# Seven modulation products moved from the last quarter of an input product into the gate product behind it

**Trace summary.** One profiled execution on the slowest core, in us unless ns is written; L12 is line 12 of the kernel. 1 busy time (PEld: TensorE's weight loads), 2 busy tenths in 40 slices (PEclk: granted clock), 3 DMA queues, 4 the chain that ended last, 5 costly groups with the idle time before them and its releaser, 6 DMA issues.

```text
span 2928.3 us, 37048 instructions
## 1 busy us (share of the span) xinstructions
PE 2837.2 (97%) x14688; PEld 2450.9 (84%) x14688; DVE 1894.9 (65%) x2395; ACT 1442.9 (49%) x2035; POOL 38.8 (1%) x48
## 2 busy tenths in 40 slices
PE   5998998999999999999999999999999999999998
PEld 4887787898889888888888888898888888888887
DVE  7898998779855567665445554545676654456554
ACT  4436544565546554644334444455546443344443
POOL 0000000000000000000000000000000000000000
PEclk9999999999999999999999999999999999999999
DMA  9996687767755555556665566555455566555664
GB/s 383 332 339 240 209 334 301 273 195 264 243 173 173 163 157 164 174 191 193 194 193 188 187 194 194 180 180 158 160 165 177 189 192 194 193 184 191 210 193 138
DMA packets 173883, 611.89 MB, mean 209 GB/s; under 512 B 19680, under 2 KB 19952, under 8 KB 173072
## 3 DMA queue, kind: packets, MB, share of 16 engines
q1 hardware_dynamic: 170912, 600.42, 61.7%
q0 software_dynamic: 1824, 6.61, 0.8%
q10 hardware_dynamic: 976, 2.51, 0.3%
HBM read 607.34 MB, written 2.11 MB: 208 GB/s over the span
## 4 chain that ended last, share of the span: by engine, by line
PE 87%; DVE 5%; DMA 3%; ACT 3%; issue 1%; SPq 0%; POOL 0%; POOLq 0%; ACTq 0%; DVEq 0%
PE ps L1965 19%; PE ps L1968 19%; PE ps L1972 19%; PE ps L1984 16%; PE ps L1994 8%; PE ps L1911 2%; DVE w_lo L1234 1%; PE ps L2188 1%; DVE raw L1367 1%; DMA raw<-in_w_ina 1%; PE ps L2167 1%; ACT w_hi L872 1%; DMA raw<-in_w_modT 1%; DMA raw<-in_w_in 0%; DMA raw<-in_w_inb 0%
## 5 line engine op out<-in xcount | busy, mean ns | idle before, releaser
L1234 DVE TENSOR_TENSOR w_lo<-raw,w_hi 128x1024 fp32r<-128x1024 f32 (+4 forms) x988 | 1150.8, 1176 | 869.8 <-ACT w_hi L872 866.7
L872 ACT ACTIVATE w_hi<-raw 128x1024 fp32r<-128x1024 f32 (+4 forms) x988 | 994.9, 1018 | 1186.1 <-PE ps L1972 649.8
L1965 PE MATMUL ps<-w_hi,hT_both 128*128 128x512 f32 (+3 forms) x1824 | 481.0, 385 | 23.0 <-DVE proj L1341 13.3
L1984 PE MATMUL ps<-hT_both,w_hi 128*128 128x512 f32 x2048 | 490.3, 391 | 0.9 <-DVE u L1315 0.9
L1968 PE MATMUL ps<-w_lo,hT_both 128*128 128x512 f32 (+3 forms) x1824 | 463.2, 376 | 0.6 <-DVE w_lo L1234 0.6
L1972 PE MATMUL ps<-w_hi,hT_both 128*128 128x512 f32 (+3 forms) x1824 | 460.2, 374 | 0.0
L1984 PEld LDWEIGHTS ps<-hT_both,w_hi 128*128 128x128 f32 x2048 | 376.3, 188 | 73.9 <-DVE u L1315 1.3
L1965 PEld LDWEIGHTS ps<-w_hi,hT_both 128*128 128x128 f32 x1824 | 328.4, 190 | 71.3 <-DVE proj L1341 17.8
L1968 PEld LDWEIGHTS ps<-w_lo,hT_both 128*128 128x128 f32 x1824 | 340.7, 189 | 50.4 <-DVE w_lo L1234 1.5
L1972 PEld LDWEIGHTS ps<-w_hi,hT_both 128*128 128x128 f32 x1824 | 339.6, 189 | 48.2
L1965 PE MATMUL ps<-w_hi,uT_hi 128*128 128x512 f32 x1024 | 275.2, 390 | 0.0
(11 more groups left out here) (255 smaller groups left out, 1563.3 us busy)
## 6 DMA issues: line engine op xcount, KB each, us to landing
raw<-in_w_up SPq DMA_DIRECT2D x256, 512.0 KB, 4.1
raw<-in_w_down SPq DMA_DIRECT2D x256, 512.0 KB, 4.3
raw<-in_w_modT SPq DMA_DIRECT2D x192, 512.0 KB, 5.5
raw<-in_w_rest SPq DMA_DIRECT2D x80, 456.0 KB, 3.5
raw<-in_w_z SPq DMA_DIRECT2D x64, 512.0 KB, 4.7
raw<-in_w_out SPq DMA_DIRECT2D x64, 512.0 KB, 4.4
raw<-in_w_rest SPq DMA_DIRECT2D x48, 344.0 KB, 3.5
raw<-in_w_oa SPq DMA_DIRECT2D x32, 512.0 KB, 3.4
```

Of the source, the lines that this page charges most:

```text
L872: act.activation(hi_blocks(L % SPLIT_SLOTS, c, w), blocks(raw, G % RAW_SLOTS, c, w), ACT.Copy).then_inc(S.hi_ready, 1)
L1234: dve.tensor_tensor(blocks(w_lo, r, c, w), blocks(raw, r, c, w), hi_blocks(s, c, w).bitcast(F32), ALU.subtract).then_inc(S.group_read, 1)
L1965: pe.matmul(o, rows(hi, c, t), wh[:, c], start=start and c == 0, stop=False)
L1984: pe.matmul(ps[:, bank(job, i, f)], wh[:, c, f * P:(f + 1) * P], hT_both[:, k0 + c].rearrange("p a n -> p (a n)"), start=k0 + c == 0, stop ...
```

**Starting point.**

| | before |
|---|---|
| time, median of 3 | 2931.69 us |
| profiled execution: its own time | 2930.15 us |
| profiled execution: its span | 2928.3 us |
| TensorE busy | 2837.2 us (97%) |
| VectorE busy | 1894.9 us (65%) |
| ScalarE busy | 1442.9 us (49%) |
| mean granted TensorE clock | 0.993 |
| chain that ended last | PE 87%, DVE 5%, DMA 3%, ACT 3% |

**Computes.**

```python
def hybrid_layer(x, c, ...):
    mod = jax.nn.silu(c) @ w_mod + b_mod              # one row of c: 3 x 2048 values
    shift, scale, gate = jnp.split(mod, 3, axis=-1)
    h = rms_norm(x, g_pre) * (1.0 + scale[:, None, :]) + shift[:, None, :]
    proj = h @ w_in                                   # 2048 -> 5648, z is the last 2048
    a_q, a_k, a_v, s_u, s_v, c_q, c_k, c_v, c_g, z = jnp.split(proj, offsets, axis=-1)
    # y_a: sliding-window attention, y_b: spatial gating, y_c: gated linear attention
    y = jnp.concatenate([y_a, y_b, y_c], axis=-1) * jax.nn.silu(z)
    out = y @ w_out
    return x + gate[:, None, :] * rms_norm(out, g_post)
```

**Patch.** The last quarter gets 7 blocks in its 16 steps instead of 14. The gate product gets 27 instead of 20 in its steps 2 to 13; its first two steps keep one each, its steps 14 to 30 keep six. `pace(total, steps)` spreads `total` blocks evenly over `steps` steps. The order of the blocks and their sum stay the same.

```diff
         parts = [(product(f"in{'abcd'[q]}0", hT, lhs0=q * QC, evac="dve" if q else "act", pinned=True),
-                  pace(16, 13) if q < QUARTERS - 1 else pace(14, 16)) for q in range(QUARTERS)]
-        parts += [(product("z0", hT), [1, 1] + pace(20, 12) + pace(6, 17)),
+                  pace(16, 13) if q < QUARTERS - 1 else pace(7, 16)) for q in range(QUARTERS)]
+        parts += [(product("z0", hT), [1, 1] + pace(27, 12) + pace(6, 17)),
                   (product("out0", hT, evac="dve", tail=1), pace(32, 30))]
```

**Outcome.** The kernel needs nearly the same time, 0.48% more.

| | before | after |
|---|---|---|
| time, median | 2931.61 us (6 runs, 2926.83 to 2934.83) | 2945.44 us (6 runs, 2942.00 to 2947.75) |
| ratio to before | | 1.0048, 95% interval 1.0037 to 1.0058 |
| profiled execution: its own time, span | 2930.15, 2928.3 us | 2946.80, 2944.9 us |
| TensorE busy | 2837.2 us | 2846.3 us |
| VectorE busy | 1894.9 us | 1895.9 us |

The medians are 13.8 us apart, and the kernel is slower by 0.48% by the ratio of the runs. The work is the same (VectorE's busy time differs by 1.0 us), so the time went into waits and a lower clock. The stage shows up when the traces are lined up on three instructions that every version has: the last but one step of quarter c (its transposes are done there), the first group of `z0`, and the spatial gating's product L2202, which TensorE reaches after step 13 of `z0`.

A forecast was written before the change was run, and what follows sets the result against it. It took TensorE's chain of waits, with stalls ending on VectorE, to bound the kernel. Gain 6.5 us and loss 6 us summed to -0.5 us, rounded to 2931.0 us, range 2925.0 to 2937.0 us.

The forecast's parts named there:

- What the last quarter gives back: Last quarter: seven products, 8.0 us of VectorE time, leave; both TensorE stalls go, gain 6 to 7 us, 6.5 taken.
- two stalls of 1.88 us and 2.30 us: Last quarter: TensorE idle twice until VectorE's running sum at L1341 came; both stalls were expected to go.
- up to 3 us of slow matmuls: Last quarter, behind the two stalls: estimated from an excess of 0.8 us for four matmuls after the second stall.
- The granted clock of 0.97: Last quarter: clock read for the stretch taken to hold the second stall, supporting up to 3 us of slow matmuls.
- What VectorE's moved time costs: Gate product, steps 2 to 13: 8.0 us return, 2 to 3 us absorbed; loss 6 us with slower matmuls.
- 1 us of slower matmuls: Gate product, steps 2 to 13: some slower matmuls after longer stalls, 1 us of the loss.
- the sum: Whole kernel: gain 6.5 us in the last quarter, loss 6 us in the gate product, together -0.5 us.
- What the loads cost: Gate product, steps 2 to 13: late gate weights from fuller raw slots, named only in the sentence on the slower side.
- the sentence on the slower side: Gate product: ten slots fill, nothing absorbed, clock lowered; loss 10 us against gain 6.5, 2935.2 us; slower by over 0.2%: 0.14.

**Why the prediction was wrong.**

The prediction was no change, 2931.0 us, 2925.0 to 2937.0 us; the kernel took 2945.44 us, against 2931.61 us before. The main cause is the ring of ten weight slots. With the seven blocks added, steps 2 to 13 of the gate product have 3.25 loads each in place of 2.67, and for six of the groups 8 to 15 the load of gate weights must wait until TensorE has finished the group three back, where it had waited for the group four back. With the seven loads alone and hardly any work on them the kernel took 2942.13 us, 17.2 us more than with the blocks left out (2924.91 us).

- **What the last quarter gives back.** It forecast 6 to 7 us, from two stalls of 1.88 us and 2.30 us, both of which were to go, and up to 3 us of slow matmuls behind them. The quarter became 6.1 us shorter: 2.8 us of idle time and 3.3 us of slow matmuls. The size held, but not in every part: a stall of 1.36 us stayed where the one of 2.30 us had been. The granted clock of 0.97 that it read for the stretch from 212 to 238 us isn't that of the second stall, which ended at 210.47 us; from 190 to 212 us, where both stalls lie, it was 0.88. In the whole time, with the blocks left out altogether, only 4.8 us arrived (2929.74 to 2924.91 us).
- **What VectorE's moved time costs.** It forecast 5 to 6 us of delay and 1 us of slower matmuls, from 8.0 us of work in a stretch where VectorE was nearly full. With the seven products run on data already there, and no loads, the cost was 6.9 us in the time and 4.6 us in the trace of this stretch. This step held: the wait for the attention's scores in step 5 grew from 2.01 us to 4.27 us because two extra products stand ahead of the score instruction, as it said. With these two steps alone at work the kernel took 2931.82 us, 1.0007 of before (0.9998 to 1.0017): 2.1 us more than the 2929.74 us beside it, where the sum had 0.5 us less, the gain 1.7 us too high and the cost 0.9 us too low. That isn't where the 13.8 us come from.
- **What the loads cost: the step that failed.** The sum held no term for them. They stood only in the sentence on the slower side ("three loads a step and more fill the ten raw slots, so that gate weights land late as well"), which had the right mechanism, and the lowered clock with it, but gave 10 us to all of the loss, work and loads together, and slower about one chance in seven. All of the loss was 22.8 us in the trace, from the first group of the gate product to the spatial gating's product, and 20.5 us in the time against the run without the blocks. Three things made it that large. The distance of the slots is a count that the plan gives before any run: 10 / 2.67 = 3.75 steps before, 10 / 3.25 = 3.08 after. ScalarE was ready for four of the gate groups 1.4 to 4.1 us before TensorE had finished the group three back, so that the whole transfer of 3.5 to 4.1 us, too, was a wait. The late weights stop more than their own product: ScalarE splits them in order with its other work, so that it waited 34.4 us for gate weights where it had waited 6.6 us, and the probabilities that TensorE needed were copied behind them. And the stops were dear twice: the granted clock from 280 to 320 us was 0.74, between its two levels, where it had been 1.00, and the first four gate matmuls behind six of the stalls took 2.05 or 2.06 us where four took 1.17 us at the upper level. Of the 22.8 us some 12.3 us are slower matmuls and 10.5 us idle time of TensorE.
- **Bytes or places.** Cutting the seven loads to a sixteenth of their size left the time at 2944.23 us, the median of four runs from 2940.63 to 2946.84 us, so the bytes account for a few us at most. DMA share was 0.54 from 280 to 320 us, lower than before (0.75). A reader who looks at the bandwidth alone finds room there, and there was.
- **Loads as such or loads a step.** With the seven blocks in steps 14 to 30 of the gate product, at under two loads a step, the same stretch took 80.39 us (79.53 us before) and the whole kernel 2931.67 us, 1.0003 of before. It is the crowding of steps 2 to 13 that costs, not seven more loads in the gate product.

The Trainium skill says on the page DMA: Bandwidth & Descriptors, in the section Anatomy of one DMA — SWDGE (gpsimd) path, that DMA engines don't wait on semaphores themselves and that any such wait is made on the issuing sequencer, before the transfer is handed out. The trace, where SyncE issues the loads, agrees: four loads are issued 0.02 us after the matmul that frees the slot, with the whole transfer of 3.53 to 4.09 us still to come. On the page TensorE: Matmul & The Clock Gate, section HAM oscillation — how this bites in real kernels, the skill tells of a kernel whose bursts of matmuls are parted by waits for DMA, so that the bursts start at the lower clock. The trace has this pattern behind the idle time of 4.31 us that a late load made: the granted clock from 310 to 315 us was 0.50, the lower level, and four matmuls at 313.21 us took 2.05 us. It has it behind another cause as well: after the 4.27 us in which TensorE waited for VectorE's score instruction the clock from 253 to 258 us was 0.50 too.

What stays open: an eleventh slot was not tried. The count of places is shown by removing loads, by shrinking them and by moving them to where they cost no place, not by adding a slot. Each kernel has one trace, and the kernels with the loads alone and with the small loads have four runs each.

**What to carry to other kernels.**

Where several streams share one ring of buffers, work out for the important stream how many of its own steps the ring reaches back (slots divided by loads a step), and compare that with how far ahead its first reader runs plus one transfer. Adding small or cheap items to the ring costs this distance whatever their size, and when it falls under that bound the cost is a round trip every few steps (here every second one), not the items' own time. A stretch in which an engine got more work and shows a lower busy share points to such a wait elsewhere. And an engine that looks full is not the whole price: here its 8 us of moved work cost 6.9 us, the places of that work in the ring 17.2 us.

**What was not expected of the hardware.**

The size of a load hardly mattered to this loss: 32 KB in place of 512 KB in seven slots changed the median by 1.2 us (2945.44 to 2944.23 us). And the two costs were nearly additive (in time 6.9 + 17.2 = 24.1 us against 20.5 us measured for both, in the traces 22.7 against 21.8 us), though work on VectorE and waits for loads could have hidden each other.
